# Two modulations move to TensorE in the first block, overflow experts change their place in the expert loop, and the second block takes plain feature tiles

**Profiler page.** One profiled execution on the slowest core, in us unless ns is written; L12 is line 12 of the kernel. 1 busy time (PEld: TensorE's weight loads), 2 busy tenths in 40 slices (PEclk: granted clock), 3 DMA queues, 4 the chain that ended last, 5 costly groups with the idle time before them and its releaser, 6 DMA issues.

```text
span 1467.5 us, 14495 instructions
## 1 busy us (share of the span) xinstructions
PE 1143.2 (78%) x5659; PEld 839.6 (57%) x5659; DVE 686.7 (47%) x848; ACT 339.8 (23%) x422; POOL 244.0 (17%) x312
## 2 busy tenths in 40 slices
PE   1899849889377677797858895787777769799995
PEld 1688649875223133152316785666666657588884
DVE  4567575533632133231126626456545647753442
ACT  1220142301110000000013113352323221555341
POOL 4301120001051140603302003011211222000000
PEclk9999869858689798999978985888888887899998
DMA  9797000205517969699498611245566547136430
GB/s 340 216 358 264 22 0 1 115 1 170 226 58 292 407 246 410 250 360 385 174 378 284 253 38 77 105 161 208 207 225 230 187 152 263 49 146 229 157 144 29
DMA packets 120374, 286.88 MB, mean 195 GB/s; under 512 B 27919, under 2 KB 53743, under 8 KB 115196
## 3 DMA queue, kind: packets, MB, share of 16 engines
q1 hardware_dynamic: 90148, 232.39, 42.2%
q0 software_dynamic: 22208, 26.37, 6.0%
q10 hardware_dynamic: 7960, 27.33, 5.4%
HBM read 333.73 MB, written 2.62 MB: 229 GB/s over the span
## 4 chain that ended last, share of the span: by engine, by line
PE 51%; DMA 21%; DVE 14%; issue 7%; POOL 2%; ACT 2%; ACTq 2%; SPq 0%; DVEq 0%; POOLq 0%
PE ps L555 14%; PE ps L2479 6%; DMA dtmp<-in_ada_w_dram 6%; DMA arena<-in_ada_w_dram 5%; DMA ring<-in_moe_w_gate_dram 4%; PE ps L2204 3%; PE ps L2343 3%; PE ps L2463 3%; DMA ring<-in_w_in_dram 2%; DVE ring_parts L560 2%; PE ps L2507 2%; PE ps L2584 2%; PE ps L2517 2%; PE ps L2206 2%; PE ps L2419 2%
## 5 line engine op out<-in xcount | busy, mean ns | idle before, releaser
L555 PE MATMUL ps<-arena_parts,macc_parts 128*128 128x512 f32 x512 | 175.8, 416 | 66.9 <-DVE macc_parts L560 66.9
L560 DVE TENSOR_TENSOR ring_parts<-ring,arena_parts 128x2048 fp32r<-128x2048 f32 x65 | 146.5, 2285 | 44.9 <-ACT arena_parts L1047 38.8
L2479 PE MATMUL ps<-ring,hT 128*32 128x512 f32 x768 | 119.5, 695 | 57.2 <-issue 51.0
L555 PEld LDWEIGHTS ps<-arena_parts,macc_parts 128*128 128x128 f32 x512 | 102.7, 201 | 90.7 <-DVE macc_parts L560 68.8
L555 PE MATMUL ps<-arena_parts,gate_parts 128*128 128x512 f32 x288 | 115.6, 401 | 7.7 <-DVE hT_parts L560 7.7
L555 PE MATMUL ps<-ring_parts,gate_parts 128*128 128x512 f32 x288 | 114.7, 398 | 0.0
L555 PE MATMUL ps<-arena_parts,hT_parts 128*128 128x512 f32 x288 | 114.5, 397 | 0.0
L2479 PEld LDWEIGHTS ps<-ring,hT 128*32 128x32 f32 x768 | 32.4, 125 | 141.1 <-issue 133.3
L555 PE MATMUL ps<-ring_parts,macc_parts 128*128 128x512 f32 x256 | 104.5, 408 | 0.0
L1047 ACT CAST arena_parts<-ring 128x2048 fp32r<-128x2048 f32 x32 | 60.3, 1907 | 79.1 <-issue 62.3
L448 POOL TENSOR_TENSOR small<-small,nhalf 128x1 f32<-128x1 f32 x16 | 10.4, 649 | 367.9 <-DVE small L482 367.9
(11 more groups left out here) (523 smaller groups left out, 1975.6 us busy)
## 6 DMA issues: line engine op xcount, KB each, us to landing
ring<-in_mlp_w_dram SPq DMA_DIRECT2D x40, 1024.0 KB, 7.2
ring<-in_moe_w_gate_dram SPq DMA_DIRECT2D x16, 2048.0 KB, 19.8
ring<-in_moe_w_up_dram SPq DMA_DIRECT2D x16, 2048.0 KB, 23.8
arena<-in_moe_w_down_dram SPq DMA_DIRECT2D x16, 2048.0 KB
ring<-in_ada_w_dram SPq DMA_DIRECT2D x24, 1024.0 KB, 12.5
ring<-in_mlp_w_dram ACTq DMA_DIRECT2D x24, 1024.0 KB, 6.8
ring<-in_w_in_dram SPq DMA_DIRECT2D x13, 1024.0 KB, 12.5
arena<-in_ada_w_dram SPq DMA_DIRECT2D x12, 1024.0 KB
```

Of the source, the lines that this page charges most:

```text
L555: ins = nc.tensor.matmul(o, l, r, start=start and i == 0, stop=stop and i == 2, skip_group_check=True)
L560: return eng.tensor_tensor(lo, x, hi.bitcast(F32), ALU.subtract)
L2479: ins = nc.tensor.matmul(ps[rows, 4, :].rearrange("p (i n) -> p i n", i=2), hT[:, k, P * (i % 2) + CAPQ * j:P * (i % 2) + CAPQ * j + CAPQ], w,
```

**Starting point.**

- median of three runs: 1457.81 us
- the profiled execution, its own time: 1469.54 us
- its span: 1467.5 us
- PE busy: 1143.2 us (78%)
- VectorE (DVE) busy: 686.7 us (47%)
- ScalarE (ACT) busy: 339.8 us (23%)
- GpSimd (POOL) busy: 244.0 us (17%)
- granted clock, mean of the core: 0.864
- DMA: 286.88 MB, mean 195 GB/s
- the chain that ended last: PE 51%, DMA 21%, DVE 14%, issue 7%

**Task.**

```python
# first block
mod = silu(c) @ ada_w + ada_b                      # 1024 x 6144
x = x + g_m * (concat(rwkv7, mlstm)(modulate(rms_norm(x), sh_m, sc_m) @ w_in) @ w_out)
h = modulate(rms_norm(x), sh_f, sc_f)
x = x + g_f * sum_over_32_experts((silu(h @ w_gate) * (h @ w_up) * cw) @ w_down)   # top 2 of 32
# second block, layer = 0, 1
shift, scale, gate = split(silu(c_2) @ ada_w_2[layer, 0] + ada_b_2[layer, 0])      # 1024 x 3072
x = x + gate * mixer(rms_norm(x, norm_w[layer, 0]) * (1 + scale) + shift)          # attention, pooling
shift, scale, gate = split(silu(c_2) @ ada_w_2[layer, 1] + ada_b_2[layer, 1])
x = x + gate * (square(relu(h @ w1[layer])) @ w2[layer])                           # 1024 x 4096 x 1024
```

**Patch.** Modulations m = 0 and m = 2 are computed on TensorE in block 1. Their weights come in 24 chunks of 1 MB (`gv_chunk`), three at a time; each chunk is multiplied by four products whose stationary operand is a column of `c` spread over 32 columns (`gv`), into four row groups of a PSUM bank; ScalarE copies each finished bank (`a_row`), and products with a selection matrix turn it into columns (`gv_columns`) or spread it over the partitions (`gv_gate`). These products stand between those of the RWKV stage, the state recurrence, the output projection and the routing. The VectorE steps for them go from the expert loop and from the MLP of layer 0, which now has 6 pieces to a step. In the expert loop the overflow items move one place back, their gate/up products stand in front of the down products of the item before them, and gate/up and turns use two PSUM banks in turn. The features of block 2 are laid out as t * 128 + p in place of p * 8 + t, which changes the source patterns of its weights and makes the sources of transposes contiguous.

```diff
-ITEMS = [("main", 0), ("over", 0), ("main", 1), ("main", 2), ("over", 1), ("main", 3), ("main", 4), ("over", 2),
-         ("main", 5), ("main", 6), ("over", 3), ("main", 7)]
+ITEMS = [("main", 0), ("main", 1), ("over", 0), ("main", 2), ("main", 3), ("over", 1), ("main", 4), ("main", 5),
+         ("over", 2), ("main", 6), ("over", 3), ("main", 7)]
 NI = len(ITEMS)
-N_MODS = [0, 4, 0, 0, 4, 0, 0, 4, 0, 0, 0, 0]
-MOD0 = [sum(N_MODS[:i]) for i in range(NI + 1)]
-MOD_DONE = {MOD0.index(12): 0}
-ADA0, ADA1, ADA2 = 24, 48, 144
-N_PIECES = 96
+GV = [(0, 0), (0, 1), (0, 2), (2, 0), (2, 1), (2, 2)]
+ADA1, ADA3 = 24, 72
+N_PIECES = 48
+FIN = {key: i + 1 for i, key in enumerate([(0, 0), (2, 0), (0, 1), (0, 2), (2, 1), (2, 2), (1, 1), (1, 2), (1, 0),
+                                           (3, 0), (3, 1), (3, 2)])}
...
+        c2_b = early[:, 384:640].rearrange("p (k n) -> p k n", k=8)
+        sel_b = early[:, 756:1012].rearrange("p (h n) -> p h n", h=2)
+        prm2 = area(64, P)
+        gv_home = {0: area(78, SLOT), 1: ring[:, 2, :], 2: hT[:, :, :].rearrange("p k t -> p (k t)"),
+                   13: area(22, SLOT), 14: area(30, SLOT), 17: area(20, SLOT), 18: area(28, SLOT)}
+        for n in range(3, 12):
+            gv_home[n] = gv_home[n - 3]
+        for n, same in ((12, 0), (15, 1), (16, 0), (19, 0), (20, 17), (21, 18), (22, 17), (23, 18)):
+            gv_home[n] = gv_home[same]
+        gv_bank = (6, 7, 2, 3, 4, 5)
+        gv_row = [macc[:, 1, 512:1024], area(12, 512), macc[:, 1, 512:1024], macc[:, 0, 0:512], macc[:, 0, 512:1024],
+                  macc[:, 1, 0:512]]
...
-                    src = xn[:, tt, P * k:P * k + P] if tiles else xn[:, tt, k::8]
+                    src = xn[:, tt, k::8] if st == "n" else xn[:, tt, P * k:P * k + P]
...
-        def ada2_chunk(sp, n):
-            m, k = n // 12, n % 12
-            vec, q = k // 4, k % 4
-            if n >= 2:
-                sp.wait_ge(v_ada2, 2 * n - 2)
-            sp.dma_start(ada2_slot[n % 2].rearrange("p (t n) -> p t n", t=2),
+        def gv_chunk(sp, n):
+            m, vec, q = GV[n // 4] + (n % 4,)
+            if n >= 3:
+                sp.wait_ge(t_gv, n - (2 if n < 13 or 19 <= n < 22 else 3 if n < 19 else 1))
+            sp.dma_start(gv_home[n].rearrange("p (t n) -> p t n", t=2),
                          A["ada_w_2"].rearrange("l j (p t) n -> (l j) p t n", t=8)
-                         [m, :, 2 * q:2 * q + 2, vec * D:(vec + 1) * D]).then_inc(ada2_in[n % 2], 16)
+                         [m, :, 2 * q:2 * q + 2, vec * D:(vec + 1) * D]).then_inc(gv_in[n % 4], 16)
 
         def sp_moe(sp):
             sp.wait_ge(v["e"], STEP["e.rk"])
             for i in range(1, NI):
                 kind, q = ITEMS[i]
-                own = list(range(MOD0[i], MOD0[i + 1]))
-                if kind == "over":
-                    for k in own[0:2]:
-                        ada2_chunk(sp, k)
-                    continue
-                left = list(range(MOD0[i - 1], MOD0[i]))[2:] if ITEMS[i - 1][0] == "over" else []
-                for c in range(6):
-                    moe_free(sp, i, c)
-                    main_in(sp, q, c)
-                    if c in (1, 3):
-                        for k in left[c - 1:c + 1]:
-                            ada2_chunk(sp, k)
-                for k in own:
-                    ada2_chunk(sp, k)
+                if kind == "main":
+                    for c in range(6):
+                        moe_free(sp, i, c)
+                        main_in(sp, q, c)
 
         def sp_tail(sp):
 
+            gv_chunk(sp, 12)
+            sp.wait_ge(t["i"], 20)
+            gv_chunk(sp, 13)
+            gv_chunk(sp, 15)
+            gv_chunk(sp, 14)
             sp.wait_ge(v["i"], STEP["i.done"])
-            for q in range(4):
+            for q in (0, 1, 3, 2):
+                if q == 2:
+                    sp.wait_ge(t_gv, 16)
                 sp.dma_start(ring[:, q, :].rearrange("p (t n) -> p t n", t=2),
-                             A["w_out"][0].rearrange("(p t) n -> p t n", t=8)[:, 2 * q:2 * q + 2, :]
+                             A["w_out"][0].rearrange("(t p) n -> p t n", t=8)[:, 2 * q:2 * q + 2, :]
                              ).then_inc(wout_in, 16)
+            gv_chunk(sp, 16)
+            sp.wait_ge(t_y, 2)
+            gv_chunk(sp, 17)
+            gv_chunk(sp, 18)
...
-            for c in (4, 5):
-                main_in(sp, 0, c)
+            main_in(sp, 0, 4)
+            for n in (19, 20, 21):
+                gv_chunk(sp, n)
             sp.wait_ge(t_out, 4)
             for c in (0, 1):
                 main_in(sp, 0, c)
+            for n in (22, 23):
+                gv_chunk(sp, n)
+            main_in(sp, 0, 5)
+            sp.wait_ge(t_gv, 24)
...
+            sp.wait_ge(v["m"], STEP["m.s"])
+            gv_chunk(sp, 0)
+            sp.wait_ge(v_ada, 44)
+            gv_chunk(sp, 1)
+            sp.wait_ge(t_win, 13)
+            gv_chunk(sp, 2)
             sp.wait_ge(t_ada, 5)
             for i, name in enumerate(("rwkv_gn_w", "rwkv_gn_b", "mlstm_hn_w")):
                 sp.dma_start(rowp[:, i, :], A[name].to_broadcast([P, 512])).then_inc(row_in, 16)
+            for n in range(3, 12):
+                gv_chunk(sp, n)
             sp_tail(sp)
...
+            def a_row(j):
+                act.wait_ge(t_gv, 4 * j + 4)
+                nc.scalar.copy(gv_row[j], ps[:, gv_bank[j], :]).then_inc(a_gv, 1)
...
-            def modulation(n):
-                vec, q = n // 4, n % 4
-                acc = macc[:, vec, :]
-                dve.wait_ge(ada2_in[n % 2], 16 * (n // 2 + 1))
-                for r in range(2):
-                    w = ada2_slot[n % 2][:, D * r:D * r + D]
-                    cc = ccol[:, 8 + 2 * q + r:9 + 2 * q + r]
-                    if 2 * q + r == 0:
-                        ins = nc.vector.tensor_scalar(acc, w, cc, None, ALU.mult)
-                    else:
-                        ins = nc.vector.scalar_tensor_tensor(acc, w, cc, acc, ALU.mult, ALU.add)
-                    ins.then_inc(v_ada2, 1)
-                    dve.wait_ge(v_ada2, 2 * n + r + 1)
...
+            def finished(m, part, bank):
+                dve.wait_ge(t_fin, FIN[m, part])
+                if part == 0:
+                    nc.vector.tensor_copy(mod2[:, m, :], ps[:, bank, 64:80] if m == 0 else ps[:, bank, 0:16]).then_inc(v_fin, 1)
+                elif m < 3:
+                    dve.wait_ge(par2_in, 16 * 8)
+                    gv = gate2[:, m, 512 * (part - 1):512 * part]
+                    nc.vector.tensor_tensor(gv, gv, ps[:, bank, :], ALU.add).then_inc(v_fin, 1)
+                else:
+                    nc.vector.tensor_copy(gate2[:, m, 512 * (part - 1):512 * part], ps[:, bank, :]).then_inc(v_fin, 1)
+
...
-            for n in pieces[0:4]:
+            for n in pieces[0:2]:
                 mod3_step(dve, n)
             v_w2_lo(dve, layer, m, j)
-            for n in pieces[4:8]:
+            for n in pieces[2:4]:
                 mod3_step(dve, n)
             v_squares_t(dve, layer, m, j, 0)
-            for n in pieces[8:12]:
+            for n in pieces[4:6]:
                 mod3_step(dve, n)
 
         def v_mlp_loop(dve, layer):
...
-                v_chunk(dve, 0, m, j, first=ch == 0, last=ch == 7, pieces=range(12 * ch, 12 * ch + 12))
+                v_chunk(dve, 0, m, j, first=ch == 0, last=ch == 7, pieces=range(6 * ch, 6 * ch + 6))
...
+            def gv(n):
+                vec, q = n // 4, n % 4
+                pe.wait_ge(gv_in[n % 4], gv_base[n % 4] + 16 * (n // 4 + 1))
+                for r in range(2):
+                    for h in range(2):
+                        quad = slice(64 * r + 32 * h, 64 * r + 32 * h + 32)
+                        ins = nc.tensor.matmul(ps[quad, gv_bank[vec], :], c2_b[:, 2 * q + r, :],
+                                               gv_home[n][:, D * r + 512 * h:D * r + 512 * h + 512], start=q == 0, stop=q == 3,
+                                               skip_group_check=True)
+                ins.then_inc(t_gv, 1)
+
+            def gv_columns(j, o):
+                pe.wait_ge(a_gv, j + 1)
+                for b in range(4):
+                    ins = nc.tensor.matmul(o[:, b:b + 5:4], gv_row[j][:, P * b:P * b + P], sel_b[:, :, 0], start=True, stop=True)
+                return ins
+
+            def gv_gate(j, h, bank):
+                pe.wait_ge(a_gv, j + 1)
+                nc.tensor.matmul(ps[:, bank, :], sel_b[:, h, :], gv_row[j], start=True, stop=True).then_inc(t_fin, 1)
+
...
+            pe.wait_ge(v_fin, 1)
+            pe.wait_ge(a["r"], STEP["r.sqrt"])
+            for n in range(3):
+                gv(n)
             pe.wait_ge(a["r"], STEP["r.gtok"])
             to_tokens(u[:, 8:12, :], 0, "r.vt")
+            for n in range(3, 6):
+                gv(n)
             pe.wait_ge(g["r"], STEP["r.rkp"])
             for tt in range(TT):
                 for i in range(4):
@@ -2306,8 +2348,14 @@
```

(132 more changed lines are left out.)

181 lines of the change are left out of this document (82 added, 99 removed), and 4 rows, old and new, of the table STEP.

**Forecast.** The prediction took VectorE's waits for pieces to bound the layer-0 MLP and DMA the expert loop. It summed 1457.8 - 75 (MLP) - 42 (loop) - 6 (pooling) + 8 (block 1) = 1343 us, range 1308 to 1382.

**Outcome.** The edit saved 10.2% of the run time.

The kernel takes 1315.95 us after the change (median of 10 runs, 1306.86 to 1323.12) against 1468.78 us before (median of 10 runs beside them, 1453.73 to 1472.89): a ratio of 0.8978, 95% interval 0.8941 to 0.9015. The forecast of 1343 us was made from the 1457.81 us of three earlier runs; it is a ratio of 0.921.

A forecast was written before the change was run, and what follows sets the result against it.

The forecast's parts named there:

- The MLP of layer 0, 75 us forecast: MLP of layer 0: halving the pieces and taking them in pairs cuts 265 us to about 190 us, gaining 75 us.
- a pair of pieces mostly lands while VectorE splits weights: MLP of layer 0: pieces taken two at a time can land during weight splitting; VectorE's work stays well under 181 us.
- The expert loop, 42 us forecast: Expert loop, held by DMA: less modulation traffic 20 us, earlier main item 1 12 us, earlier gate/up and one finish 10 us.
- 20 us on the 12.6 MB of modulation: Expert loop: removing this traffic gives 39 us at 322 GB/s, counted as 20 us because part lay in gaps.
- about 10 us together with a closing product: Expert loop: earlier overflow gate/up products and one finish of 7.7 us together give 10 us.
- Loading main item 1 right behind main item 0: Expert loop: main item 1 no longer waits for overflow item 0; most of a 22.3 us wait goes, counted 12 us.
- Block 1, 8 us of cost forecast: Block 1: 96 added products, partly in idle time, but TensorE waits in order for three chunks in flight; charged 8 us.
- 11 us of TensorE for 96 products: Block 1: the added products' TensorE time, from 3.62 us for 32, partly in idle time.
- Pooling, 6 us of gain forecast: Pooling: it loses one finish, a gain of 6 us.
- The case against the change, about 1475 us: Late chunks stall block 1 by 24 times 4 us, layer-0 MLP near 245 us, expert loop gains nothing; slower by over 1%: 0.02.

**Why the prediction had the direction and the main cause right, and the gain too small.**

The main cause of the faster kernel is the MLP of layer 0. There VectorE summed twelve 256 KB pieces of modulation weights in each of eight steps, from two slots, in groups of four, and TensorE waited 66.9 us for the squared activations that VectorE prepares behind them. With six pieces in groups of two TensorE does not wait once its products have begun. From the first product to the last the MLP fell from 268.6 to 185.5 us, 83.1 us of the 152.7 us between the two profiled spans. Of these, 66.9 us are the waits; the other 16 us are the same products done faster, TensorE being busy for 201.7 us at a granted clock of 0.86 before and for 185.4 us at 0.99 after. Two runs show that it is this. The kernel before with all its VectorE steps but only two pieces loaded took 1372.86 us beside 1453.19 us, and this MLP 185.7 us. The kernel after with twelve pieces to a step again, in groups of four, took 1399.97 us; counted from the end of the attention output products, the MLP took 275.8 us, where it took 279.3 us before and 196.2 us after.

**The MLP of layer 0, 75 us forecast.** The mechanism was read correctly from the trace before: about 80 us more than for the same products in layer 1, with VectorE idle in front of steps of 0.75 us. The term was 8.1 us too small. It counted 265 us where the eight steps took 268.6 us, and it left 190 us for them, where they took 185.5 us, as in layer 1 (184.9 us). It put the whole difference down to VectorE's waits; a fifth of it was the clock that the waits had kept down. The first product comes 10.7 us behind the attention output in both kernels. It was right to expect that a pair of pieces mostly lands while VectorE splits weights, and that VectorE's own work fits: it is busy 115.6 us of 185.5 us.

**The expert loop, 42 us forecast.** The loop lost 47.1 us (35 to 52 us by the other profiles of the old loop, 339.8 and 356.3 us), so the sum was near, but its parts were wrong. I had put 20 us on the 12.6 MB of modulation that leave the loop, from the DMA rate of 322 GB/s. Taken out of the kernel before alone, they gave a ratio of 0.999 (interval 0.9951 to 1.0028); put back into the kernel after, they cost 6.1 us of the loop (17 us of the kernel by its ratio, the rest of it unexplained). In the old loop they were loaded where the DMA would have stood still, since the ring was held by overflow weights. The step that failed is the reading of a mean rate as a limit: the DMA ran at about 410 GB/s or at nearly nothing, in turn, and what set the time was how long it stood. What shortened that most was the order of the products, for which I had counted about 10 us together with a closing product: with the overflow gate/up products back behind the down products the loop took 27.4 us more. Loading main item 1 right behind main item 0 was forecast at 12 us and measured as 16.7 us, with the old order put back.

**Block 1, 8 us of cost forecast.** The cost came about as forecast: the inversions end 7.8 us later (3 to 10 us by the other profiles) and output projection with routing took 4.1 us more. That the price was near is luck: I counted 11 us of TensorE for 96 products by taking 32 records for 32 products, but each float32 product leaves two records, and the trace after has 192 of them, 0.99 us for eight at full clock, which is 24 us. Most of that lies in gaps: with the products cut to 8 columns the inversions ended only 1.5 us sooner. What I missed is the other side of it. The recurrence between them, in which TensorE works in short bursts, fell from 53.8 to 37.1 us, because the added products raised its granted clock from 0.53 to 0.83. Why the same code in that stretch ran at 1.00 and took 31.6 to 31.7 us in four other profiles is open. The kernel before with products on constants in those gaps took 36.3 us there at a clock of 1.00, a kernel ratio of 0.9862; the kernel after with its modulation products cut to 8 columns took 48.0 us at 0.59. So block 1 as a whole became 4.8 us shorter instead of 8 us longer.

**Pooling, 6 us of gain forecast.** The stretch is 2.1 us shorter. The closing products of the modulation did stand on the chain before (3.46 and 3.09 us), but beside them, from 1222.4 to 1228.3 us, VectorE added the residuals of the second half of the tokens and normed them. After the change the closing products are gone and the chain runs over these additions. From the last MLP product to the transposes of the second half it is 6.6 us before and 6.5 us after, so that nothing was gained there. The 2.1 us lie behind it, in the products that are left; no run tells the layout from the clock there. The step that failed took the time of a link of the chain for a gain without asking what ran beside it.

**The attention stage, nothing forecast.** It is 10.3 us shorter between the two profiles (181.0 and 170.7 us), but the other profiles do not repeat it: the old code took 175.2 to 178.3 us there and the new one 177.8 to 180.6 us. One part does repeat. The 16 products (32 records) that add up the columns of modulation 1 took 7.40 us in all four profiles with the old layout and 3.46 to 3.67 us in all six with the new one, so this part belongs to the layout, or to the clock with it. Some 6 us are not the change: from the softmax transposes to the output products the kernel before took 20.2 us and the kernel after 13.8 us, but the kernel before with two pieces loaded took 14.9 us with the same code there, and the kernel after with twelve pieces 20.2 us.

**The end of the program, nothing forecast.** About 4 us more lie behind the last VectorE instruction (8.2 us before, 4.4 us after). It is 8.2 to 8.3 us in all five profiles of kernels with 96 pieces in VectorE's program and 4.3 to 4.4 us in the five with 48; no run tells why.

In sum, the forecast gain was 114.8 us from 1457.8 us and the measured one 152.8 us from 1468.8 us. The 38 us between them are, in the profiled spans, the recurrence (16.7 us), the attention stage (10.3 us, not repeated elsewhere), the MLP of layer 0 (8.1 us), the MLP of layer 1 with the end (5.3 us) and the expert loop (5.1 us), less what pooling did not give (3.9 us) and what the waits in block 1 cost beyond the charge (3.9 us). The term that was missing is the recurrence's clock, and no term of the forecast stood for it. The case against the change, about 1475 us, does not come out of its own terms: 24 waits of 4 us and a gain of 20 us in the MLP of layer 0 make about 1534 us.

**What to carry to other kernels.**

When loads are summed from two slots, count how many steps stand in a row: the pair that is already there is nearly free, and each further pair waited here for most of a transfer (2.1 to 2.7 us in the last step of the MLP of layer 0 in the kernel before, where a transfer took 3.0 us), at a mean rate of the DMA of only 188 GB/s. For a loop whose ring is freed by products, look at the DMA's rate in fine slices. Here it alternated between full and nothing; taking traffic away gave nothing that could be measured, and products moved forward so that they free the ring sooner gave the most. TensorE work that can be put into gaps of a chain of short products may cost less than nothing; try it with products on constants first.

**What the hardware showed.**

- TensorE's granted clock in the state recurrence went with the products that stood between its links. With none added it was 0.53 to 0.54 in three profiles (53.1 to 53.8 us); with modulation products cut to 8 columns it was 0.59 (48.0 us), with the whole ones 0.83 (37.1 us) and, for the same code in four other profiles, 1.00 (31.6 to 31.7 us); with 32 products on constants it was 1.00 (36.3 us). What made the 0.83 is open. A product of the recurrence took 0.43 us (its two records together) at 1.2 GHz and 0.22 us at 2.4 GHz. The Trainium skill, page "TensorE: Matmul & The Clock Gate", section "Part 1: The HAM clock gate (the "warmup" mystery)", says that "the default state is throttled, and activity releases the throttle". By that the filler products had to shorten the stretch; the trace agrees, 53.8 to 36.3 us.
- Weight loads from a strided source are slower at the same clock. In the MLP of layer 1, at 0.99, the load of a 128x128 block for a transpose took 204 ns with every fourth word before and 139 ns with words in a row after; the products between hid most of it (186.2 us and 184.9 us for the whole MLP). First the kernel before, then the kernel after (duration ns min/median/max, first and last start us):

```profile
L1159 PEld LDWEIGHTS ps<-ident,macc x64: 197/204/212, 1279.6 to 1440.0; 128*128 128x128 f32 x64
```

```profile
L1189 PEld LDWEIGHTS ps<-ident,macc x64: 138/139/146, 1131.5 to 1291.5; 128*128 128x128 f32 x64
```

  The Trainium skill, page "SBUF — State Buffer", section "Door 1: The DMA port swizzle", names lines of 16 bytes in SBUF, four float32 words, and a penalty for each access that crosses to a new one. A step of four words touches a new line each time; the trace agrees in kind, with 65 ns for 128 columns.
- The DMA held about 410 GB/s for some 70 us at a time in the expert loop (eight slices of 8.7 us in the kernel before), with pauses of some 10 to 20 us between.
